# Loading the lower expert matrices in one transfer each, with a new split of the activations over the partitions

## What was changed

Experts 3 to 27, 25 of the 32, get their lower matrix in one transfer of 4 MB in which each partition receives 32 KB in one piece; experts 0 to 2 and 28 to 31 keep two transfers of half that size. Partition p now holds rows 8p to 8p+7 of the lower matrix in place of rows 4p to 4p+3 of each half. For this the activation columns are split over the two halves of the PSUM bank by alternate groups of four: the upper products read four columns, leave out four, and so on. The bias rows are loaded and rounded to fit, and TensorE waits once for a whole lower matrix.

```diff
-        b1_rows = cut(4096, 2 * HALF).rearrange("p (g n) -> p g n", g=2)
+        b1_whole = cut(4096, 2 * D)
+        b1_rows = b1_whole.rearrange("p (g j c) -> p g j c", g=2, c=8)[:, :, :, 0:4]
+        b1_view = b1_parts[:, :, :].rearrange("p g (j c) -> p g j c", c=4)
...
-        w2_v = exp_w2[0].rearrange("e (q p c) n -> e q p (c n)", q=2, c=4)
+        w2_v = exp_w2[0].rearrange("e (p c) n -> e p (c n)", c=KF)
...
             def load_down(e, u):
-                sp.dma_start(ring[:, u:u + 2, :].rearrange("p a f -> p (a f)"), w2_v[e, (u - KD) // 2])\
+                first = (u - KD) * SLOTF
+                sp.dma_start(ring[:, u:u + 2, :].rearrange("p a f -> p (a f)"), w2_v[e, :, first:first + 2 * SLOTF])\
                     .then_inc(ring_in[u], 16)
...
+            def down_whole(e, turn):
+                sp.wait_ge(ring_used[NRING - 1], turn)
+                sp.dma_start(ring[:, KD:NRING, :].rearrange("p a f -> p (a f)"), w2_v[e]).then_inc(ring_in[KD], 16)
+
...
                 low_even(e_even, times)
-                down(e_before, e_before)
+                down_whole(e_before, e_before)
                 low_odd(e_odd, times)
-                down(e_even, e_even)
+                down_whole(e_even, e_even)
...
-            b1_v = exp_b1[0].rearrange("e (g q n) -> q e g n", g=2, q=2)
             for i in range(4):
-                g.dma_start(b1_rows[E * i:E * (i + 1), :, :], b1_v[i % 2]).then_inc(b1_in, 16)
+                first = 4 * (i % 2)
+                g.dma_start(b1_whole[E * i:E * (i + 1), 0:2 * D - first], exp_b1[0, :, first:2 * D]).then_inc(b1_in, 16)
...
-            w1_parts = [(ps, q, 2 * i + q) for i, ps in enumerate((lin_ps, up_ps)) for q in range(2)]
+            def every_other_four(row, q):
+
+                return row.rearrange("p (j c) -> p j c", c=8)[:, :, 4 * q:4 * q + 4]
+
+            w1_parts = [(ps, q, i) for i, ps in enumerate((lin_ps, up_ps)) for q in range(2)]
 
             def up_product(k, rows, which=w1_parts):
                 for ps, q, n in which:
-                    last = mm(ps[q * SLOT:(q + 1) * SLOT, :], xgT[:, k % 4, k // 4, :], rows[:, n * HALF:(n + 1) * HALF],
+                    last = mm(ps[q * SLOT:(q + 1) * SLOT, :].rearrange("p (j c) -> p j c", c=4), xgT[:, k % 4, k // 4, :],
+                              every_other_four(rows[:, n * D:(n + 1) * D], q),
                               start=False, stop=(k == KD - 1), skip_group_check=True)
                 return last
 
-            def down_products(turn, arrived):
+            def down_products(turn, arrived, arrived_last):
                 pe.wait_ge(actT_ready, turn)
                 for k in range(KF):
                     u = KD + k // 2
-                    if k % 4 == 0:
+                    if k == 0:
                         pe.wait_ge(ring_in[u], arrived)
+                    elif k == 4 and arrived_last is not None:
+                        pe.wait_ge(ring_in[u], arrived_last)
```

More of the change, by code:

```diff
@@ L439, in _ @@
                 low_even(e_even, times)
-                down(e_before, e_before)
+                down_whole(e_before, e_before)
                 low_odd(e_odd, times)
-                down(e_even, e_even)
+                down_whole(e_even, e_even)
             e_back = 2 * TURNED + 2
             low_even(e_back, TURNED + 1, four=(0,))
-            down(e_back - 1, e_back - 1)
+            down_whole(e_back - 1, e_back - 1)
             low_even(e_back, TURNED + 1, four=(4,))
-            down(e_back, e_back)
+            down_whole(e_back, e_back)
             low_odd(e_back + 1, TURNED + 1)
-            down(e_back + 1, e_back + 1)
+            down_whole(e_back + 1, e_back + 1)
             sp.wait_ge(*done("dve", "pairs"))
@@ L461, in _ @@
                 low_even(e_even, times)
-                down(e_even, turn_even)
+                down_whole(e_even, turn_even)
                 low_odd(e_odd, times)
-                down(e_odd, turn_odd)
+                down_whole(e_odd, turn_odd)
             for e, turn in ((E - 4, sp.snap(late_pair * 2)), (E - 3, sp.snap(late_pair * 2 + 1))):
@@ L724, in _ @@
                     act.wait_ge(b1_in, 64)
-                    a.activation(b1_parts[:, :, :], b1_rows, ACT.Copy).then_inc(*tell("act", "b1_hi"))
+                    a.activation(b1_view, b1_rows, ACT.Copy).then_inc(*tell("act", "b1_hi"))
             for t in range(NT):
@@ L1035, in _ @@
             dve.wait_ge(*done("act", "b1_hi"))
-            v.tensor_tensor(b1_parts[DH:P, :, :], b1_rows[DH:P, :, :], b1_parts[DH:P, :, :].bitcast(f32), ALU.subtract)\
+            v.tensor_tensor(b1_view[DH:P], b1_rows[DH:P], b1_view[DH:P].bitcast(f32), ALU.subtract)\
                 .then_inc(*tell("dve", "b1_lo"))
@@ L1562, in down_products, with expert @@
                         last.then_inc(ring_used[u], 1)
-            def expert(turn, turn_next, arrived, arrived_low, last_turn, odd, pairs_in=None):
+            def expert(turn, turn_next, arrived, arrived_low, last_turn, odd, pairs_in=None, arrived_last=None):
                 if last_turn is not None:
@@ L1612, in expert @@
                 turn_block(xg_ps, xg_rows).then_inc(xg_turned, 1)
[L1614 to L1618, removed]
+                down_products(turn, arrived, arrived_last)
+            expert(1, 2, 16, 16, None, False, pairs_in={2: 16, 6: 16}, arrived_last=16)
+            expert(2, 3, 32, 16, 1, True, pairs_in={2: 16, 5: 16, 6: 16}, arrived_last=32)
+            expert(3, 4, 48, 32, 2, False, pairs_in={1: 16, 2: 32, 6: 32}, arrived_last=48)
             expert(4, 5, 64, 32, 3, True, pairs_in={2: 32, 6: 32})
@@ L1631, in _ @@
                 expert(turn, turn_next, pe.snap(late_pair * 32 + 16 * parity + 16), arrived_low, last_turn, parity == 1,
-                       pairs_in={6: 48})
+                       pairs_in={6: 48}, arrived_last=64 + 16 * parity)
             n_it = pe.snap(last_pair * 2 + 2)
@@ L1635, in _ @@
             arrived_low = pe.snap(last_pair * 16 + 16)
-            expert(turn, n_it, pe.snap(last_pair * 32 + 16), arrived_low, before, False, pairs_in={2: 48, 6: 64})
+            expert(turn, n_it, pe.snap(last_pair * 32 + 16), arrived_low, before, False, pairs_in={2: 48, 6: 64},
+                   arrived_last=96)
             pe.wait_ge(xgT_ready, n_it)
@@ L1670, in _ @@
             turn_block(y_ps, act_rows).then_inc(act_turned, 1)
-            down_products(n_it, pe.snap(last_pair * 32 + 32))
+            down_products(n_it, pe.snap(last_pair * 32 + 32), 112)
             embed(1, [1]).then_inc(*tell("pe", "ppj1"))
```

## What the kernel has to compute

```python
def _moe(h, router_w, router_b, w1, b1, w2, b2):
    ...
    out = jnp.zeros_like(h)
    for e in range(N_EXPERTS):
        gu = h @ w1[e] + b1[e]                 # w1[e]: 1024 x 2048
        g_lin, up = jnp.split(gu, 2, axis=-1)
        g_lin = jnp.minimum(g_lin, SWIGLU_LIMIT)
        up = jnp.clip(up, -SWIGLU_LIMIT, SWIGLU_LIMIT)
        act = (up + 1.0) * (g_lin * jax.nn.sigmoid(SWIGLU_ALPHA * g_lin))
        out = out + comb[..., e:e + 1] * (act @ w2[e] + b2[e])   # w2[e]: 1024 x 1024
    return out
```

## Baseline

| what | before |
|---|---|
| median of 3 runs | 1122.71 us |
| the profiled execution, its own time | 1123.55 us |
| its span in the profile | 1121.8 us |
| TensorE matmul busy | 1065.3 us (95%) |
| VectorE / ScalarE busy | 312.0 us (28%) / 180.4 us (16%) |
| moved by DMA | 437.60 MB, mean 390 GB/s over the span |
| chain that ended last, by engine | PE 55%, DMA 40% |
| lower products waiting for their weights | 21.4 us |

### Profiler output for the unedited kernel

One profiled execution on the slowest core, in us unless ns is written; L12 is line 12 of the kernel. 1 busy time (PEld: TensorE's weight loads), 2 busy tenths in 40 slices (PEclk: granted clock), 3 DMA queues, 4 the chain that ended last, 5 costly groups with the idle time before them and its releaser, 6 DMA issues.

```text
span 1121.8 us, 12954 instructions
## 1 busy us (share of the span) xinstructions
PE 1065.3 (95%) x5423; PEld 490.1 (44%) x5423; DVE 312.0 (28%) x599; ACT 180.4 (16%) x270; POOL 48.2 (4%) x62
## 2 busy tenths in 40 slices
PE   9999999999999999999999999999999999989997
PEld 8999984333333333333333333333333333333336
DVE  4756644212211111111111222211111111111136
ACT  4547432100000000000000000000000000000036
POOL 0160131000000000000000000000000000000000
PEclk9999999999999999999999999999999999999999
DMA  8656989999999999999999999999999999999981
GB/s 265 205 171 235 358 308 359 427 434 429 429 431 428 428 432 431 430 431 430 430 433 427 412 430 432 432 433 430 425 430 430 431 431 431 429 430 426 429 352 38
DMA packets 42868, 437.60 MB, mean 390 GB/s; under 512 B 4332, under 2 KB 20216, under 8 KB 23896
## 3 DMA queue, kind: packets, MB, share of 16 engines
q1 hardware_dynamic: 41768, 434.18, 92.9%
q0 software_dynamic: 1072, 3.02, 0.8%
HBM read 436.14 MB, written 1.05 MB: 390 GB/s over the span
## 4 chain that ended last, share of the span: by engine, by line
PE 55%; DMA 40%; ACT 2%; DVE 1%; issue 1%; SPq 0%; POOL 0%; POOLq 0%; DVEq 0%; ACTq 0%
DMA ring<-in_exp_w 20%; DMA stream<-in_exp_w 19%; PE bank L1547 18%; PE bank L1559 14%; PE bank L1279 7%; PE bank L1534 3%; PE bank L1513 2%; PE bank L1435 2%; PE bank L1520 1%; PE bank L1411 1%; PE bank L1399 1%; PE bank L1691 1%; ACT work L748 1%; PE bank L1253 1%; PE bank L1313 1%
## 5 line engine op out<-in xcount | busy, mean ns | idle before, releaser
L1559 PE MATMUL bank<-ring,work 128*64 128x512 f32 x1024 | 228.8, 596 | 28.0 <-DMA ring<-in_exp_w 21.4
L1547 PE MATMUL bank<-ring,work 128*64 128x512 f32 x1024 | 229.8, 605 | 8.0 <-DMA ring<-in_exp_w 8.0
L1547 PE MATMUL bank<-stream,work 128*64 128x512 f32 x1024 | 225.9, 597 | 6.9 <-DMA stream<-in_exp_w 6.9
L1559 PEld LDWEIGHTS bank<-ring,work 128*64 128x64 f32 x1024 | 71.3, 137 | 163.4 <-issue 130.2
L1547 PEld LDWEIGHTS bank<-ring,work 128*64 128x64 f32 x1024 | 72.6, 139 | 156.7 <-issue 142.6
L1547 PEld LDWEIGHTS bank<-stream,work 128*64 128x64 f32 x1024 | 72.4, 138 | 152.2 <-issue 142.6
L744 ACT ACTIVATE work<-work 128x512 f32<-128x512 f32 x31 | 19.5, 630 | 731.9 <-DVE work L1132 731.9
L1126 DVE CAST pick<-half_ident 128x128 fp32r (+1 forms) x31 | 7.0, 227 | 362.7 <-PE bank L1547 362.7
L1100 DVE COPY work<-bank 128x512 f32<-128x512 f32 x32 | 22.1, 692 | 236.1 <-PE bank L1559 236.1
L1279 PE MATMUL bank<-parts 128*128 128x256 f32 x672 | 81.6, 283 | 0.0
L1279 PEld LDWEIGHTS bank<-parts 128*128 128x128 f32 x672 | 80.8, 192 | 0.7 <-issue 0.7
(11 more groups left out here) (244 smaller groups left out, 765.0 us busy)
## 6 DMA issues: line engine op xcount, KB each, us to landing
ring<-in_exp_w SPq DMA_DIRECT2D x77, 2048.0 KB, 19.3
ring<-in_exp_w SPq DMA_DIRECT2D x25, 4096.0 KB, 27.2
stream<-in_exp_w SPq DMA_DIRECT2D x25, 4096.0 KB, 28.7
stream<-in_exp_w SPq DMA_DIRECT2D x13, 2048.0 KB, 18.1
stream<-in_w_in SPq DMA_DIRECT2D x15, 1024.0 KB, 6.1
ring<-in_w_out SPq DMA_DIRECT2D x2, 2048.0 KB, 10.3
ring<-in_ple_gate_w SPq DMA_DIRECT2D x4, 1024.0 KB, 28.4
stream<-in_w_branch_pool SPq DMA_DIRECT2D x1, 2048.0 KB, 14.1
```

The costliest lines, as they stand in the source:

```text
L1547: last = mm(ps[q * SLOT:(q + 1) * SLOT, :], xgT[:, k % 4, k // 4, :], rows[:, n * HALF:(n + 1) * HALF], start=False, stop=(k == KD - 1), s ...
L1559: last = mm(y_ps[q * SLOT:(q + 1) * SLOT, :], actT[:, k % 4, k // 4, :], w2u[:, k % 2, q * HALF:(q + 1) * HALF], start=(k == 0), stop=(k = ...
```

## Expected

The prediction took weight transfers filling the DMA engines as the limit, TensorE just behind. About 1.0 us gained from fewer packets, with no cost for the whole-matrix wait, gave 1121.5 us, between 1117.5 and 1124.0 us.

## Timing with the edit

The kernel now needs 0.76% more time.

| what | after |
|---|---|
| median of 3 runs | 1130.82 us (1130.61 to 1133.73) |
| ratio to the kernel before | 1.0076, 95% interval 1.0063 to 1.0090 |
| the profiled execution, its own time | 1133.73 us |
| its span in the profile | 1132.0 us |
| TensorE matmul busy | 1074.7 us (95%) |

The change costs 8.1 us by the medians. The profiled execution is the longest of the three, so its trace has 10.2 us more span than the trace before; the other two have spans of 1128.9 and 1129.1 us.

A forecast was written before the change was run, and what follows sets the result against it.

The forecast's parts named there:

- no loss from waiting for a whole lower matrix: Lower products of merged experts: TensorE starts later but finishes inside its slack, so waiting should cost nothing.
- an issue 3.6 us later still finds the engines fed: Lower-matrix loads: buffer freed 3.6 us (half the lower products) later, with some 14 us of other transfers still ahead.
- the delay from issue to landing, 19.3 us: Weight loads: a half lands 19.3 us after its issue, of which its own 2 MB is 4.9 us.
- 14 us of other work ahead of a transfer: DMA queue: some 14 us of other transfers lie ahead of a half, so a later issue leaves no gap.
- The slack of 1.3 us for each expert: Expert matmuls: TensorE idles about 1.3 us for each of 32 experts, which absorbs later lower products.
- the 42.9 us behind it: TensorE's three large expert matmul groups: 28.0, 8.0 and 6.9 us idle ahead, nearly all put down to weight transfers.
- the sum: Whole kernel: about 1.0 us gained from fewer packets, nothing lost to the whole-matrix wait, giving 1121.5 us.
- fewer and larger pieces are faster: Joined halves of 25 experts: 3200 packets fewer, 200 per engine at about 5 ns, about 1.0 us gained.
- the difference of two long stretches: Middle against late weight stretch: 2.330 against 2.335 us per MB, 0.005 us for one more packet per engine.
- a slower read by fours: Upper products, strongest way to slower: broken read makes them 20% longer, 2.8 us per expert, 1171 us; slower had chance 0.14.

## Review

### Why the prediction was wrong

The prediction was 1121.5 us, between 1117.5 and 1124.0 us, with no loss from waiting for a whole lower matrix. Measured were 1130.82 us, 8.1 us slower than before.

**The main cause of the 8.1 us: the DMA engines run dry where the loads change their order.** Around expert 14 the queue turns from "upper matrix of the next expert, then lower matrix" to "upper, then lower of the same expert". There each lower matrix has only some 10 us of other transfers ahead of it, one 4 MB half of an upper matrix at 430 GB/s, and it is issued only when TensorE has used up the lower matrix before it. With halves TensorE multiplied the first while the second arrived and was done 3.65 us after the last byte, the first half of the buffer free sooner still. With one transfer it starts when all has landed and needs 7.1 us at full clock, 10.06 us in the profiled execution, where the granted clock was 0.66 of full speed from 600 to 610 us. So the next lower matrices were issued at 612.07 and 638.95 us in place of 598.96 and 627.31 us, and the DMA share fell to 0.73 (610 to 620 us) and 0.28 (630 to 640 us), 10.8 us of transfers not made, against 1.8 us before. The kernel before with nothing but the one transfer, in its old layout of two 16 KB pieces per partition, took 1129.94 us, 7.0 us more than the kernel before measured with it (1122.95 us). With the matrices of experts 12 to 17 put back to halves in that kernel, 19 of 25 still whole, it took 1124.27 us against 1122.82 us, so the six carried 5.5 of the 7.0 us; from 600 to 640 us its DMA engines moved 403 GB/s, against 320 GB/s with all 25 whole and 415 GB/s before.

**The step that failed: "an issue 3.6 us later still finds the engines fed".** It took the delay from issue to landing, 19.3 us, a median over all 77 transfers of 2 MB (13 of them pieces of upper matrices), and found 14 us of other work ahead of a transfer. In the steady part this was right: from 350 to 550 us the DMA share stays 1.00 and TensorE, later by half a product, keeps inside its slack. But a median says nothing of the one place where the queue ahead is short. The slack of 1.3 us for each expert was an average too, and of the 42.9 us behind it the profile puts 36.3 us down to weights: from 610 to 640 us TensorE was busy for 29.72 of 30 us before the change and had nearly none. The step also took the lateness as 3.6 us, and TensorE was 6.4 us later against the landing (10.06 against 3.65 us): 3.4 us for the other half at full clock, and 3.0 us for the lower clock, which the whole product met behind its longer wait of 2.55 us.

**A cost that the sum did not have: the bias rows.** They are now read as whole rows, 0.53 MB more than before (3.55 MB in place of 3.02 MB in GpSimd's queue), at a time when the DMA engines are full (share 0.96 to 1.02 from 150 to 180 us before) and TensorE is about to begin the first upper matrix. With the bias rows alone loaded whole, 0.40 MB more, the kernel before took 1125.68 us, 2.7 us more than the 1122.95 us measured with it: its first upper product waited 2.08 us for weights and began 2.15 us later. The diff showed this load; the prediction did not price it.

**What held: fewer and larger pieces are faster.** Two experts take 58.29 us in the steady part of the changed kernel (lower products at 427.11, 485.40 and 543.68 us in its chain) against 58.44 us before (424.83, 483.27 and 541.72 us), 0.075 us per matrix. Over 25 matrices that would be 1.9 us; the prediction had 1.0 us from the difference of two long stretches. It comes from the size of the pieces, not from the single transfer: in the kernel with one transfer of two 16 KB pieces per partition two experts took 58.45 us (394.71, 453.16 us).

**What did not come: a slower read by fours.** The prediction's strongest way to slower was that reading four columns and leaving out four makes the upper products 20% longer, 1171 us in all. It is absent: 64 of these products take 13.96 us in the changed kernel and 13.95 us before.

```profile
612.80 13.96 PE L1558 MATMUL bank<-stream,work 128*64 128x512 f32 x64
```

The Trainium skill's page "SBUF — State Buffer" (section "Specifications (TRN2)") says that SBUF is read in lines of 16 bytes and that at least two accesses to a line are needed for full bandwidth; four f32 columns are such a line, and the trace agrees, with 13.96 against 13.95 us.

The three parts add up: 7.0 us for the one transfer and 2.7 us for the bias rows, each measured alone, less 1.9 us for the larger pieces, worked out from the steady part, make 7.8 us; measured were 8.1 us. The sum is good to some 0.7 us, not to 0.3: with experts 12 to 17 in halves the kernel took 1126.27 us in the new layout, 3.45 us over the kernel before, and 1.45 us over it in the old one, a difference of 2.0 us where 2.7 us less 19 x 0.075 us would be 1.3 us.

### What to carry to other kernels

Merging two loads into one does more than save an issue: the consumer starts half a transfer later and frees its buffer later, and where a buffer has no double this lateness is handed on to the next issue. Look for the place with the shortest queue ahead of that issue (a change of order, a first or last turn), and price it there; a median from issue to landing hides it. A small load that grows in a stretch where the DMA engines are full belongs into the sum as well.

### What was not expected of the hardware

TensorE's granted clock mostly fell behind quite short waits. Behind waits of about 2.5 us the changed kernel's lower products took 8.5 to 10.06 us, behind one of 1.14 us they took 7.09 us. The windows of the changed kernel around expert 14, behind a wait of 2.55 us:

```profile
600.00:605.00 5.00, 3.04 (x8) 1.01 (x10) 0.14 (x1) 0.00 (x0) 0.00 (x0) 0.62 1.02 439
605.00:610.00 5.00, 5.00 (x18) 1.42 (x16) 0.00 (x0) 0.00 (x0) 0.00 (x0) 0.70 0.91 393
```

The clock is at its lower level, 1.2 GHz, for part of both. Before, the same waiting came in two pieces of some 1.2 us around the first half of the product, and the clock stayed at 1.00. But not every such wait had that effect: in the kernel with one transfer in the old layout a wait of 2.62 us, ended at 570.04 us, was followed by a product of 7.09 us. How much of the 8.1 us the clock made was not isolated.

The bias rows cost more than their bytes: 0.40 MB more would be 0.9 us at 430 GB/s, and 2.7 us were measured. Much of this is time in the DMA engines: from 140 to 200 us the packets of GpSimd's queue, which loads them, took 8.7% of the engines' time before and 12.1% with the bias rows alone loaded whole, 2.0 us more for 0.46 MB more in that stretch (packets, MB, share):

```profile
q0 software_dynamic: 682, 1.75, 8.7%
...
q0 software_dynamic: 699, 2.21, 12.1%
```

Why these packets take so long, no run shows.
